# Paged attention of a decoding step: cache rows gathered one request later, the small softmax steps issued after the transposes

## What was changed

The wait ahead of a gather is on the values of the request one before, not two before; it holds for request 1 also. On TensorE, the parts "bounds", "spread" and "turned" are issued after `turn(t)` and ahead of `weigh(t - 1)`; the other parts stay ahead of `turn(t)`. The order on VectorE and ScalarE is unchanged.

```diff
+        LINKS = ["bounds", "spread", "turned"]
...
                 q = 2 * b + half
-                if b >= 2:
-                    pool.wait_ge(S("paged_pe"), pe_did(b - 2, f"values{half}"))
+                if b:
+                    pool.wait_ge(S("paged_pe"), pe_did(b - 1, f"values{half}"))
...
                 for b, what in parts_at(t):
-                    paged(b, what)
+                    if what not in LINKS:
+                        paged(b, what)
                 turn(t)
+                for b, what in parts_at(t):
+                    if what in LINKS:
+                        paged(b, what)
                 if t:
                     weigh(t - 1)
```

## The program it belongs to

```python
def mla_prompt_attn(...):      # per head and block of 128 queries
    s = einsum('bqhd,bkhd->bhqk', qi, k) * ATTN_SCALE     # causal mask
    p = softmax(s); o = einsum('bhqk,bkhd->bqhd', p, v)

def mla_paged_attn(...):       # 8 requests, one new token each
    past_ckv = cache_ckv[page_table].reshape(B, -1, KV_LORA)   # 4096 x 256 for each request
    past_kr = cache_krope[page_table].reshape(B, -1, QK_ROPE)  # 4096 x 32
    s_past = (q_lat @ past_ckv^T + q_rope @ past_kr^T) * ATTN_SCALE
    p = softmax(concat([s_past, s_new]))
    o_lat = p[..., :T] @ past_ckv + p[..., T:] @ ckv
    return einsum('blhc,chd->blhd', o_lat, w_uv)
```

## Baseline

| | |
|---|---|
| median of 3 runs | 1404.96 us (1400.87 to 1409.37) |
| profiled execution | 1403.81 us, its span 1402.0 us |
| granted TensorE clock, mean | 0.959 |
| PE / DVE / ACT / POOL busy | 93% / 62% / 44% / 15% |

### Profiler output for the unedited kernel

How to read it: one execution, slowest core, us unless ns; L and a number is a source line. 1 busy time by engine, 2 the same in 40 slices (tenths; PEclk the granted TensorE clock), 3 DMA queues, 4 the chain that set the end, 5 groups by cost and what they waited for, 6 DMA issues and landing times.

```text
span 1402.0 us, 22312 instructions
## 1 busy us (share of the span) xinstructions
PE 1310.8 (93%) x8147; PEld 1070.0 (76%) x8147; DVE 862.4 (62%) x1300; ACT 623.7 (44%) x881; POOL 203.4 (15%) x277
## 2 busy tenths in 40 slices
PE   5999999799889998999789996999999999997997
PEld 5887999588667775766678874888888888874885
DVE  4321555377744553545545556988888888855663
ACT  4334224423122231322433215788888888854332
POOL 1110000123124222220001002000000000003541
PEclk9999999999779999999899998999999999998999
DMA  7317110135379999890375537698666999984551
GB/s 269 113 57 170 38 52 28 66 122 174 128 252 375 344 332 331 286 332 2 127 293 196 208 127 279 244 338 318 233 234 234 338 396 397 397 334 136 188 193 61
DMA packets 140926, 306.40 MB, mean 219 GB/s; under 512 B 23441, under 2 KB 57874, under 8 KB 140482
## 3 DMA queue, kind: packets, MB, share of 16 engines
q1 hardware_dynamic: 119730, 229.82, 46.7%
q0 software_dynamic: 14976, 54.53, 10.7%
q10 hardware_dynamic: 6096, 20.45, 4.0%
HBM read 251.27 MB, written 53.49 MB: 217 GB/s over the span
## 4 chain that ended last, share of the span: by engine, by line
PE 45%; DVE 2%; DMA 2%; issue 1%; ACT 1%; POOL 0%; POOLq 0%; SPq 0%; ACTq 0%; DVEq 0%
PE pb L2257 6%; PE pb L2259 6%; PE pb L2258 6%; PE pb L2281 3%; PE pb L2283 3%; PE pb L2282 3%; PE pb L2573 2%; PE pb L2574 2%; PE pb L2575 2%; PE pb L1771 2%; PE pb L1773 2%; PE pb L1772 2%; PE pb L2242 1%; PE pb L1683 1%; PE pb L1795 1%
## 5 line engine op out<-in xcount | busy, mean ns | idle before, releaser
L1454 ACT ACTIVATE prob<-pb,nmx 128x1024 f32<-128x1024 f32 (+3 forms) x64 | 47.4, 740 | 179.7 <-DVE nmx L1499 179.7
L2436 DVE TENSOR_TENSOR low_gate<-raw_gate,high_gate 128x2048 fp32r<-128x2048 f32 x44 | 99.2, 2290 | 24.1 <-ACT high_gate L2340 23.9
L2436 DVE TENSOR_TENSOR low_down<-raw_down,high_down 128x2048 fp32r<-128x2048 f32 x44 | 98.9, 2289 | 17.8 <-ACT high_down L2340 17.8
L2436 DVE TENSOR_TENSOR low_up<-raw_up,high_up 128x2048 fp32r<-128x2048 f32 x44 | 99.0, 2290 | 3.6 <-ACT high_up L2340 1.5
L516 PE MATMUL pb<-hH,blkH 128*128 128x344 f32 x264 | 84.6, 321 | 0.0
L517 PE MATMUL pb<-hL,blkH 128*128 128x344 f32 x264 | 84.5, 320 | 0.0
L518 PE MATMUL pb<-hH,blkL 128*128 128x344 f32 x264 | 84.5, 320 | 0.0
L2340 ACT CAST high_gate<-raw_gate 128x2048 fp32r<-128x2048 f32 x44 | 82.1, 1910 | 4.4 <-DMA raw_gate<-in_w_gate 2.4
L2340 ACT CAST high_up<-raw_up 128x2048 fp32r<-128x2048 f32 x44 | 82.5, 1925 | 1.1 <-SPq L2181 0.8
L2340 ACT CAST high_down<-raw_down 128x2048 fp32r<-128x2048 f32 x44 | 82.0, 1913 | 0.3 <-issue 0.2
L1308 PE MATMUL pb<-kh,qh 128*128 128x512 f32 (+2 forms) x192 | 79.7, 526 | 1.1 <-DVE yt L1172 1.1
(11 more groups left out here) (430 smaller groups left out, 3287.1 us busy)
## 6 DMA issues: line engine op xcount, KB each, us to landing
colsA<-in_cache_t SPq DMA_DIRECT2D x256, 144.0 KB
raw_gate<-in_w_gate SPq DMA_DIRECT2D x32, 1024.0 KB, 9.4
raw_up<-in_w_up SPq DMA_DIRECT2D x32, 1024.0 KB, 10.1
raw_down<-in_w_down SPq DMA_DIRECT2D x32, 1024.0 KB, 9.1
y_d<-yo ACTq DMA_DIRECT2D x22, 512.0 KB, 6.4
y_d<-zero SPq DMA_DIRECT2D x16, 512.0 KB
raw<-in_w_blk SPq DMA_DIRECT2D x15, 512.0 KB, 3.4
xt<-in_x_all SPq DMA_DIRECT2D x9, 512.0 KB, 5.7
```

Source lines behind the costliest of these rows:

```text
L2436: dve.tensor_tensor(part(low_[w], c), part(raw[w], c), part(high[w], c).bitcast(F32), ALU.subtract).then_inc(S(w + "_low"), 1)
```

## Forecast, written ahead of the run

From 400 to 640 us it took TensorE (busy 28.0 of 28.0 us per request) and the DMA (share 1.03) as both near the limit. Gather 4 plus links 5 minus 1 gave 8 us: 1397 us from 1404.96, range 1390 to 1407.

## Timing with the edit

New time over old: 0.9951, so close to no change.

| | before | after |
|---|---|---|
| median | 1404.59 us (1397.1 to 1414.44, 16 runs) | 1398.42 us (1393.82 to 1405.39, 16 runs) |
| profiled execution's span | 1402.0 us | 1396.5 us |
| granted TensorE clock, mean | 0.959 | 0.966 |

The ratio is 0.9951, with a 95% interval of 0.9929 to 0.9972: about 7 us faster. One execution further down, of 1888.76 us at a granted clock of 0.646, is a slow one; it counts in its kernel's median and not in its ratio.

What follows compares the result with a forecast made beforehand.

Steps and rivals of the forecast that it cites:

- The gather's term: TensorE's column wait, 400 to 640 us: half of 6.9 us goes, with some lowered clock behind it; 4 us gained.
- the relief of the start: Request 1's gather leaves the full DMA at 419.55 us: some 4.2 MB, about 11 us of DMA; columns gain only part.
- The prediction's own caveat: Column loads: their three buffers cap how far they run ahead, so they gain only part of the 11 us.
- That values would not wait for rows: Gathers: 10 us to issue, about 11 to land, in a turn of about 28 us, so values should not wait.
- The links' term: TensorE's 4.9 us of row-sum waits, covered behind the turns: 4 to 5 us gained, 1 us taken off for VectorE.
- neutral case: TensorE at the columns: it meets them sooner and waits there for what it gained; within 0.5%, chance 0.41.
- a later copy on VectorE: VectorE's next copy of turned probabilities comes behind its link part, after the turn; mostly hidden, 1 us taken off.

## Looking back

### Why the prediction was right in its total and wrong in its terms

The prediction was 1397 us with a range of 1390 to 1407; 1398.42 was measured. The total is right, but it was made of two terms that were each wrong, in opposite directions.

The main cause of the gain is that each request's gather of cache rows goes out one request later. With that part of the change alone the kernel took 1399.27 us against 1406.65 (ratio 0.9948), as much as the whole change (0.9951). It works through the column tiles that TensorE's scores wait for, loaded through the same DMA engines: with the column loads halved, the move gave nothing (0.9939 with it, 0.9935 without).

**The gather's term was 4 us and is about 7.** The prediction took it that half of the one column wait of 6.9 us would go, with some of the clock behind it. With the column loads halved the kernel before reached a ratio of 0.9935, so the column stream cost it about 9 us, of which moving the gathers alone gave back all but 0.1%. The trace held a price of that size: 6.9 us of waiting and about 4 us of work at half clock behind it, by estimate 2 us more (the rows are further down). What was too small is the share that was expected to go, half instead of nearly all.

**Its mechanism, less DMA traffic beside the columns, was right, but the relief of the start was not what counted.** The step said that the crowded start would be relieved of 4.2 MB. With request 1's gather alone moved out of the start, to where request 2's goes out, the kernel took 1408.75 us, ratio 1.0016: no gain, and a column wait of 10.6 us where two gathers now went out together. With request 1's gather left there and all others one request later it took 1399.28 us, ratio 0.9962, and the trace of its fastest execution has no column wait. Both results fit one account: what counts is that one gather fewer, some 11 us of DMA, has gone out by the time the columns fall behind, whichever one it is. The prediction's own caveat, that three buffers cap how far the columns run ahead, fits too, as room at the start is worth little: the DMA share there fell from 1.05 to 0.72 in that run, and no time came of it. That values would not wait for rows was right: no trace of this case has a wait of TensorE for rows in this phase. After the change the eight pieces of a request's gather each landed 9.2 us after their issue (median), and issuing all eight takes 10 us, in a turn of about 28 us.

**The links' term was 4 us net and is nothing that can be measured.** This is the step that failed. The links are the three small softmax steps that were put behind the transposes. The 4.9 us of waits for the row sums were covered as said (0.6 us left in the full change), but they were counted as time gained. The links alone took 1408.69 us against 1406.65, ratio 1.0019 (0.9997 to 1.0041). TensorE reached the column tiles sooner and waited there: 8.7 us in two pieces, the first of them about 90 us earlier in the phase than before. With the column loads halved the same edit took the ratio from 0.9935 to 0.9894, about 6 us, by intervals that just overlap. So the gain is very likely there, and the column stream takes it back. The prediction had this as its neutral case in words, with "a faster TensorE meets the columns sooner", and left it out of the sum, though it had read TensorE and the DMA as full in the same stretch.

**The price of a wait was too low.** In that run without a column limit the links gained about 6 us, though the row-sum waits fell only from 5.1 to 0.6 us and 1.0 us of new waits for the exponentials came in. The prediction had counted 5 us and taken off 1 for a later copy on VectorE; the 1 us came, but as the wait of a turn that starts sooner. The trace of the kernel before shows what a wait can cost beyond itself, in stretches around its longest wait for the row sums (434 to 436 us), around the column wait (544 to 551 us) and around the second longest wait for row sums (622 to 624 us). The last line is from the opening of the phase. The columns are us, busy time of TensorE, its weight loads, VectorE, ScalarE and GpSimd, then granted clock, DMA share and GB/s:

```profile
434.00:436.00 2.00, 0.15 (x2) 0.00 (x0) 0.56 (x3) 1.76 (x6) 0.00 (x0) 0.99 1.05 395
436.00:442.00 6.00, 5.99 (x23) 5.04 (x24) 2.29 (x8) 1.04 (x3) 0.00 (x0) 0.50 1.04 395
...
544.00:551.00 7.00, 0.25 (x1) 0.00 (x0) 1.64 (x4) 1.10 (x2) 0.00 (x0) 0.83 1.05 402
551.00:555.00 4.00, 3.82 (x72) 3.50 (x73) 0.00 (x0) 0.00 (x0) 0.00 (x0) 0.50 1.06 312
```

```profile
622.00:624.00 2.00, 0.40 (x2) 0.00 (x0) 0.16 (x2) 1.34 (x6) 0.00 (x0) 0.93 0.95 286
624.00:626.00 2.00, 1.95 (x9) 1.59 (x10) 1.33 (x5) 0.57 (x2) 0.00 (x0) 0.50 1.01 259
626.00:630.00 4.00, 4.00 (x15) 2.32 (x17) 0.69 (x1) 0.48 (x1) 0.00 (x0) 0.50 1.03 320
...
497.00:503.00 6.00, 6.00 (x56) 3.51 (x57) 3.65 (x9) 1.31 (x4) 0.05 (x1) 1.00 0.70 228
...
406.00:414.00 8.00, 8.00 (x37) 7.62 (x37) 2.21 (x9) 0.13 (x2) 4.28 (x6) 0.50 0.41 128
```

Behind a wait of 1.9 us, and again behind one of 1.65 us, stand 6 us at the half clock (0.50, the 1.2 GHz level), in which TensorE is busy throughout. By the granted clock that is 3 us' worth of full-clock work, so by estimate each costs about 3 us beyond itself. In the full change, with the links behind the turns, the clock in 430 to 445 us was 1.00, where it had been 0.77. The two estimates together, some 6 us on top of the waits, are more than the links gained without a column limit (about 6 us in all), so a wait doesn't always cost that much: with the columns halved and the links in their old place, the clock was back at 1.00 by 622 us, 4.5 us after the end of a wait of 1.9 us. By the Trainium skill, page "TensorE: Matmul & The Clock Gate", section "What's actually happening", the array is throttled by default and activity releases it. The rows around the three waits agree. The last row shows that a pause right ahead is not needed: from 406 to 414 us the clock was 0.50, with TensorE busy for 8.00 of 8 us and for all of the 6 us ahead of it; as the clock fell, it worked on 32 matmuls of only 8 columns each (402.9 to 407.7 us). The three shorter waits for row sums, 0.25 to 0.73 us, leave the clock at 1.00, as from 497 to 503 us behind one of 0.39 us.

What stays open: the traced execution with the gathers alone moved still waited 5.8 us for columns against 6.9, so that its 7 us in the medians are not all seen in that trace. Only the run with all but request 1 moved shows waits that are gone, and that in its fastest execution. The clock in the opening of the phase, 0.53 to 0.83 from trace to trace, was not put to a test. And the full change was not run with halved columns, so whether its links give anything on top of its gathers is bounded only by 0.9951 against 0.9948. Its trace, with 7.0 us of column waits, fits that the columns take the links' gain back there too, but this is not shown.

### What to carry to other kernels

Where an engine and the DMA are both near full in the same stretch, removing an engine's short waits pays nothing until the transfers it meets next come earlier; test it by halving those transfers. One such run tells what they cost, and one more for each other edit what it would be worth without them. Try a prefetch later, if its data allow it and another stream through the same DMA engines is the one that is waited for: here a request's gather took 10 us to issue and each piece about 10 more to land, in a turn of 28 us, and issuing it two requests ahead cost 7 us. And relief is worth having where the tight stream can still use it: room at the start, where the columns' three buffers cap how far they run ahead, gave no time here.

### What the runs showed of the hardware

- GpSimd's gathers delay SyncE's column loads, though they go out from different queues. With two requests' gathers in one stretch of 28 us TensorE waited 10.6 us for columns in the next 29 us; with one or none in that stretch, and the links in their old place, it didn't wait for columns there. By the Trainium skill, page "DMA: Bandwidth & Descriptors", section "Rules for kernel authors", DMAs issued from different engines run on the same 16 DMA engines and interleave; these runs agree.
- The median time from the issue of one piece of a gather to its landing was 11.4 us in the kernel before, 9.2 us after the change, 8.0 us with all but request 1 moved, and 6.6 us with the links moved and the columns halved. It does not go with the kernel's time: with request 1's gather alone moved it was 8.2 us, and nothing was gained.
- In the trace of the kernel before, pauses of TensorE of 1.9 and 1.65 us were each followed by 6 us at the half clock, with TensorE busy all through; pauses of 0.25 to 0.73 us at the same instruction left the clock at 1.00. Another 8 us at the half clock, from 406 to 414 us, had no pause right ahead of it; the clock fell while TensorE worked on 32 matmuls of 8 columns.
